# Expert gathers of a mixture-of-experts layer, made for two experts at a time from tokens split once

**Profiler page.** The page is one execution under the profiler, slowest core; times in us unless marked ns, Lnnn a source line. Parts: engine busy times, 40 slices in busy tenths (PEclk is TensorE's granted clock), DMA queues, the critical chain, the costliest instruction groups (busy, mean ns, idle before and its releaser), DMA issues.

```text
span 2233.4 us, 29567 instructions
## 1 busy us (share of the span) xinstructions
PE 1965.2 (88%) x9224; PEld 1633.4 (73%) x9224; DVE 1664.8 (75%) x2294; ACT 1143.7 (51%) x1600; POOL 36.5 (2%) x47
## 2 busy tenths in 40 slices
PE   2968999877799999999999999585779998678998
PEld 2956887656678888888888888564768877466886
DVE  7877666967498989898898989675676668566554
ACT  2434444333277777777777777424344443434443
POOL 2000000000000000000000000000000000000000
PEclk9988999876699999999999999786689998679999
DMA  7965873964189999999999999373457866435662
GB/s 266 363 204 187 263 250 121 335 201 164 57 287 339 368 337 364 336 350 354 340 362 338 366 337 368 134 248 91 134 178 260 261 209 207 112 112 160 216 208 85
DMA packets 368358, 551.03 MB, mean 247 GB/s; under 512 B 35715, under 2 KB 292998, under 8 KB 368230
## 3 DMA queue, kind: packets, MB, share of 16 engines
q1 hardware_dynamic: 353120, 542.56, 71.9%
q10 hardware_dynamic: 14278, 6.70, 2.2%
q0 software_dynamic: 832, 0.30, 0.1%
HBM read 548.38 MB, written 1.08 MB: 246 GB/s over the span
## 4 chain that ended last, share of the span: by engine, by line
PE 75%; DVE 14%; DMA 5%; issue 3%; ACT 2%; SPq 0%; ACTq 0%; POOL 0%; DVEq 0%; POOLq 0%
PE ps L381 21%; PE ps L383 21%; PE ps L382 21%; PE ps L773 2%; DVE mod_acc L1370 2%; PE ps L919 2%; DVE units_low L376 2%; DMA raw_units<-in_w_in 1%; PE ps L827 1%; PE ps L762 1%; PE ps L750 1%; DMA raw_units<-in_attn_w_qkv 1%; DVE x_tokens L1396 1%; DMA raw_units<-in_conv_w_in 1%; DVE x_normed L1395 1%
## 5 line engine op out<-in xcount | busy, mean ns | idle before, releaser
L376 DVE TENSOR_TENSOR units_low<-raw_units,units_high 128x1024 fp32r<-128x1024 f32 (+2 forms) x840 | 983.5, 1219 | 213.1 <-ACT units_high L372 207.7
L372 ACT ACTIVATE units_high<-raw_units 128x1024 fp32r<-128x1024 f32 (+2 forms) x840 | 845.3, 1057 | 355.0 <-PE ps L383 230.4
L381 PE MATMUL ps<-units_high,hT_high 128*128 128x512 f32 (+2 forms) x1592 | 636.5, 400 | 70.4 <-DVE units_low L376 30.1
L382 PE MATMUL ps<-units_low,hT_high 128*128 128x512 f32 (+2 forms) x1592 | 631.6, 397 | 0.0
L383 PE MATMUL ps<-units_high,hT_low 128*128 128x512 f32 (+2 forms) x1592 | 631.3, 397 | 0.0
L381 PEld LDWEIGHTS ps<-units_high,hT_high 128*128 128x128 f32 (+1 forms) x1592 | 306.4, 192 | 141.0 <-issue 38.1
L383 PEld LDWEIGHTS ps<-units_high,hT_low 128*128 128x128 f32 (+1 forms) x1592 | 305.3, 192 | 67.2
L382 PEld LDWEIGHTS ps<-units_low,hT_high 128*128 128x128 f32 (+1 forms) x1592 | 306.0, 192 | 65.9
L381 PE MATMUL ps<-units_high,aT_high 128*128 128x512 f32 x616 | 252.5, 410 | 0.0
L1370 DVE SCALAR_TENSOR_TENSOR mod_acc<-mod_in,silu_c,mod_acc 128x1024 f32<-128x1024 f32 x192 | 243.9, 1280 | 6.2 <-DMA mod_in<-in_mod_w 3.2
L382 PE MATMUL ps<-units_low,aT_high 128*128 128x512 f32 x616 | 242.9, 394 | 0.0
(11 more groups left out here) (229 smaller groups left out, 1570.0 us busy)
## 6 DMA issues: line engine op xcount, KB each, us to landing
raw_units<-in_moe_w_gate SPq DMA_DIRECT2D x352, 256.0 KB, 4.4
raw_units<-in_moe_w_up SPq DMA_DIRECT2D x352, 256.0 KB, 5.6
raw_units<-in_moe_w_down SPq DMA_DIRECT2D x176, 512.0 KB, 6.1
mod_in<-in_mod_w SPq DMA_DIRECT2D x96, 512.0 KB, 5.8
mod_in<-in_w_mod SPq DMA_DIRECT2D x96, 512.0 KB, 5.5
raw_units<-in_w_gu SPq DMA_DIRECT2D x176, 256.0 KB, 3.3
raw_units<-in_w_down SPq DMA_DIRECT2D x44, 512.0 KB, 4.1
raw_units<-in_w_in SPq DMA_DIRECT2D x32, 512.0 KB, 8.5
```

Of the source, the lines that this page charges most:

```text
L372: eng.activation(whi[:rows, n % H, 0:width], raw[:rows, n % R, 0:width], ACT.Copy).then_inc(f.hi, 1)
L376: eng.tensor_tensor(low[:rows, n % R, 0:width], raw[:rows, n % R, 0:width], whi[:rows, n % H, 0:width].bitcast(F32), ALU.subtract).then_in ...
L381: pe.matmul(dst, ah, bh, start=start, stop=False, **kw)
L382: pe.matmul(dst, ah, bl, start=False, stop=False, **kw)
```

**Timings so far.**

- median of 3 runs: 2230.7 us
- the profiled execution: own time / span: 2235.24 / 2233.4 us
- TensorE busy (matmul): 1965.2 us, 88% of the span
- VectorE / ScalarE busy: 1664.8 us, 75% / 1143.7 us, 51%
- chain that ended last: TensorE 75%, VectorE 14%, DMA 5%
- 640 to 1340 us (seven experts): VectorE waits for ScalarE's high part of a unit: 30.3 us in 56 waits
- 640 to 1340 us: the DMA queue waits for TensorE to free a slot: 213.3 us in 399 waits

**Reference program.**

```python
def swiglu(h, w_gate, w_up, w_down):
    return (jax.nn.silu(h @ w_gate) * (h @ w_up)) @ w_down

def moe_swiglu(h, w_router, w_gate, w_up, w_down):       # h (1, 256, 1024), 8 experts of 1024 x 2816
    logits = jnp.einsum('bsd,de->bse', h, w_router, preferred_element_type=jnp.float32)
    top_val, top_idx = lax.top_k(logits, TOP_K)           # TOP_K = 2
    top_w = jax.nn.softmax(top_val, axis=-1)
    gates = jnp.sum(jax.nn.one_hot(top_idx, N_EXPERTS, dtype=jnp.float32) * top_w[..., None],
                    axis=-2).astype(h.dtype)
    out = jnp.zeros_like(h)
    for e in range(N_EXPERTS):
        out = out + gates[..., e:e + 1] * swiglu(h, w_gate[e], w_up[e], w_down[e])
    return out
```

**Patch.** After the router's logits are under way, the tokens are split once into tokens_high (ScalarE) and tokens_low (VectorE), both fp32r. The one-hot matrices of two experts stand side by side, 256 columns, also fp32r. A gather is made in two halves of four chunks; each half is 16 matmuls of 256 columns, 8 for the high part into two PSUM banks and 8 for the low part into two others, and the two parts are copied out by ScalarE and VectorE, each waiting for the matmuls alone. In the second expert of a pair the first half stands behind the last transposes, the second half between the last two down steps. The loops of all engines run over pairs, with two experts in their bodies.

```diff
-    hot = ex("gather_hot", [P, T, P])
+    hot = ex("gather_hot", [P, T, 2, P], F32R)
+    tokh = ex("tokens_high", [P, T, D], F32R)
+    tokl = ex("tokens_low", [P, T, D], F32R)
...
-        def gather(value):
-
-            pe.wait_ge(s_hot, value)
-            for c in range(DC):
-                for t in range(T):
-                    last = pe.matmul(ps[:, 2 + c // 4, (c % 4) * P:(c % 4 + 1) * P], xn[:, t, c * P:(c + 1) * P],
-                                     hot[:, t, :], start=t == 0, stop=t == T - 1)
+        def gather(half, high, rest):
+
+            for tok, bank in ((tokh, high), (tokl, rest)):
+                for i in range(4):
+                    c = 4 * half + i
+                    for t in range(T):
+                        last = pe.matmul(ps[:, bank + i // 2, (i % 2) * S:(i % 2 + 1) * S],
+                                         tok[:, t, c * P:(c + 1) * P], hot[:, t, :, :].rearrange("p a b -> p (a b)"),
+                                         start=t == 0, stop=t == T - 1)
             last.then_inc(s_gat, 1)
...
         pe.wait_ge(s_hbe, 2)
-        gather(1)
+        pe.wait_ge(s_hbl, 2)
+        pe.wait_ge(s_hot, 1)
         pe.wait_ge(s_mga, 4)
-
-        def expert(it):
+        gather(0, 0, 4)
+        gather(1, 2, 6)
+
+        def expert(pair, sub):
+            it = 2 * pair + sub
+
+            def gather_first():
+                pe.wait_ge(s_hot, pair + 2)
+                gather(0, 2, 4)
+
+            def gather_second():
+                pe.wait_ge(s_xeh, 2 * pair + 3)
+                pe.wait_ge(s_xel, 2 * pair + 3)
+                gather(1, 2, 4)
...
-            swiglu(fa, N_MOE, STEPS, 1, it, first=[(s_xel, it + 1), (fa.act, STEPS + STEPS * it)],
-                   hooks={("after_T", 1): scat0, ("after_T", 2): scat1, ("after_T", 3): hot_T,
-                          ("before_T", STEPS): lambda: gather(it + 2)})
-
-        with pe.Fori(0, E) as it:
-            expert(it)
+            hooks = {("after_T", 1): scat0, ("after_T", 2): scat1, ("after_T", 3): hot_T}
+            if sub == 1:
+                hooks["after_T", STEPS] = gather_first
+                hooks["after_T", STEPS + 1] = gather_second
+            swiglu(fa, N_MOE, STEPS, 1, it, column=sub * P, hooks=hooks,
+                   first=[(s_xeh, 2 * pair + 2), (s_xel, 2 * pair + 2), (fa.act, STEPS + STEPS * it)])
+
+        with pe.Fori(0, E // 2) as it:
+            for sub in range(2):
+                expert(it, sub)
...
-        def xe_high(v):
-            ac.wait_ge(s_gat, v)
-            ac.activation(hTh[:, 0:DC, 0:P], ps[:, 2:4, :].rearrange("p a (c s) -> p (a c) s", c=4), ACT.Copy)\
-                .then_inc(s_xeh, 1)
+        def xe_high(half, gathered, bank):
+            ac.wait_ge(s_gat, gathered)
+            ac.activation(hTh[:, 4 * half:4 * half + 4, :].rearrange("p a s -> p (a s)"),
+                          ps[:, bank:bank + 2, :].rearrange("p a b -> p (a b)"), ACT.Copy).then_inc(s_xeh, 1)
...
             def gathered():
-                xe_high(it + 2)
+                xe_high(0, 2 * pair + 3, 2)
+                xe_high(1, 2 * pair + 4, 2)
 
             ac.activation(small[:, 127:128], ident[:, 0:1], ACT.Silu)
-            swiglu(fa, N_MOE, STEPS, 1, it, hooks={3: hotT_out, STEPS: gathered}, opening=lambda: y_high(it))
+            swiglu(fa, N_MOE, STEPS, 1, it, hooks={3: hotT_out, STEPS: gathered} if sub else {3: hotT_out},
+                   opening=lambda: y_high(it))
...
+        for t in range(T):
+            ve.wait_ge(s_hbe, t + 1)
+            ve.tensor_tensor(tokl[:, t, :], ps[:, 2 * t:2 * t + 2, :].rearrange("p a b -> p (a b)"),
+                             tokh[:, t, :].bitcast(F32), ALU.subtract).then_inc(s_hbl, 1)
         ve.wait_ge(s_lg, 1)
...
         for t in range(T):
-            last = ve.tensor_scalar(hot[:, t, :], table[:, C_IO:C_IO + P], rank[:, t, 0:1], None, ALU.is_equal)
+            for sub in range(2):
+                last = ve.tensor_scalar(hot[:, t, sub, :], table[:, C_IO:C_IO + P], rank[:, t, sub:sub + 1], None,
+                                        ALU.is_equal)
         last.then_inc(s_hot, 1)
 
-        def xe_low(v):
-            ve.wait_ge(s_xeh, v)
-            ve.tensor_tensor(hTl[:, 0:DC, 0:P], ps[:, 2:4, :].rearrange("p a (c s) -> p (a c) s", c=4),
-                             hTh[:, 0:DC, 0:P].bitcast(F32), ALU.subtract).then_inc(s_xel, 1)
+        def xe_low(half, gathered, bank):
+            ve.wait_ge(s_gat, gathered)
+            ve.tensor_copy(hTl[:, 4 * half:4 * half + 4, :].rearrange("p a s -> p (a s)"),
+                           ps[:, bank:bank + 2, :].rearrange("p a b -> p (a b)")).then_inc(s_xel, 1)
...
+            hooks = {1: lambda: add_scattered(0, 1 + 2 * it), 2: lambda: add_scattered(1, 2 + 2 * it),
+                     3: next_hot if sub else gate_now}
+            if sub:
+                hooks[STEPS] = lambda: (xe_low(0, 2 * pair + 3, 4), xe_low(1, 2 * pair + 4, 4))
```

More of the change, by code:

```diff
@@ L229, in build @@
     yl = ex("y_low", [P, D], F32R)
-    hot = ex("gather_hot", [P, T, P])
+    hot = ex("gather_hot", [P, T, 2, P], F32R)
+    tokh = ex("tokens_high", [P, T, D], F32R)
+    tokl = ex("tokens_low", [P, T, D], F32R)
     hotT = ex("scatter_hot", [P, S], F32R)
     hf = ex("hT_whole", [P, DC, S])
-    rank = ex("ranks", [P, T, 2 * E + 1])
+    rank = ex("ranks", [P, T, 2 * E + 2])
     gts = ex("gates", [P, T, 2 * E])
-    now = ex("rank_gate_now", [P, 2, T])
+    now = ex("rank_gate_now", [P, 3, T])
     rt = ex("router_tmp", [P, 16, T, E])
@@ L298, in build @@
     s_rw, s_rwh, s_rws = sem("router_in_s"), sem("router_high_s"), sem("router_split_s")
-    s_hb, s_hbe = sem("h_back_in_psum"), sem("h_tokens_ready")
+    s_hb, s_hbe, s_hbl = sem("h_back_in_psum"), sem("h_tokens_high"), sem("h_tokens_split")
     s_lg, s_le, s_lex, s_msk, s_rk, s_flag = (sem(n) for n in (
@@ L484, in experts_pass @@
                   ffn_source(wg[bass.ds(e * D, D), :], wu[bass.ds(e * D, D), :], wd[bass.ds(e * F, F), :]), it)
-        with sp.Fori(0, E) as it:
-            experts_pass(it, it)
+        with sp.Fori(0, E // 2) as it:
+            for sub in range(2):
+                experts_pass(2 * it + sub, 2 * it + sub)
         sp.wait_ge(s_flag, 1)
@@ L490, in _ @@
         with sp.If(more > 0):
-            with sp.Fori(E, 2 * E) as it:
-                experts_pass(it, it - E)
+            with sp.Fori(E // 2, E) as it:
+                for sub in range(2):
+                    experts_pass(2 * it + sub, 2 * it + (sub - E))
         with sp.Else():
@@ L791, in y_transposes, with swiglu @@
                 last.then_inc(s_yTp, 1)
-        def swiglu(f, n0, step0, tiles, it=0, first=(), hooks=None, gate=None):
+        def swiglu(f, n0, step0, tiles, it=0, first=(), hooks=None, gate=None, column=0):
             units, steps = FFN_UNITS * it, STEPS * it
@@ L810, in swiglu @@
                                 k = 2 * u + kk
+                                at = column + t * P
                                 last = product(pe, ps[:, gu_bank(j, tiles) + t, :],
-                                               hTh[:, k, t * P:(t + 1) * P], hTl[:, k, t * P:(t + 1) * P],
+                                               hTh[:, k, at:at + P], hTl[:, k, at:at + P],
                                                whi[:, n % H, kk * 512:(kk + 1) * 512],
@@ L948, in hot_T @@
                 for t in range(T):
-                    last = pe.transpose(ps[:, 7, t * P:(t + 1) * P], hot[:, t, :], ident)
+                    last = pe.transpose(ps[:, 7, t * P:(t + 1) * P], hot[:, t, sub, :].bitcast(F32), ident)
                 last.then_inc(s_hTp, 1)
-            swiglu(fa, N_MOE, STEPS, 1, it, first=[(s_xel, it + 1), (fa.act, STEPS + STEPS * it)],
-                   hooks={("after_T", 1): scat0, ("after_T", 2): scat1, ("after_T", 3): hot_T,
-                          ("before_T", STEPS): lambda: gather(it + 2)})
-        with pe.Fori(0, E) as it:
-            expert(it)
+            hooks = {("after_T", 1): scat0, ("after_T", 2): scat1, ("after_T", 3): hot_T}
[5 more added lines that the diff above has]
+        with pe.Fori(0, E // 2) as it:
+            for sub in range(2):
+                expert(it, sub)
         pe.wait_ge(s_flag, 1)
@@ L960, in _ @@
         with pe.If(more > 0):
-            with pe.Fori(E, 2 * E) as it:
-                expert(it)
+            with pe.Fori(E // 2, E) as it:
+                for sub in range(2):
+                    expert(it, sub)
         with pe.Else():
@@ L965, in _ @@
         done = E + E * more
-        pe.wait_ge(s_xel, done + 1)
+        pe.wait_ge(s_xeh, E + 2 + E * more)
+        pe.wait_ge(s_xel, E + 2 + E * more)
         scatter(0, done + 1, 1 + 2 * done)
@@ L1212, in _ @@
         for t in range(T):
-            ac.activation(xn[:, t, :], ps[:, 2 * t:2 * t + 2, :].rearrange("p a b -> p (a b)"), ACT.Copy)\
```

(63 more changed lines are left out.)

**Forecast.** The prediction took TensorE as the bound while the experts run and summed -13.4 (gathers) + 6.9 (stalls) + 1 (first gather) = -5.5 us, giving 2225 us, between 2216 and 2236.

**Outcome.** New time over old: 1.0089, so slower.

The changed kernel takes 2252.35 us, the median of 6 runs (2249.68 to 2255.31), beside 2232.94 us for 6 runs of the kernel before: ratio 1.0089, 95% interval 1.0068 to 1.011. It is 19.4 us slower. Its profiled execution took 2254.61 us with a span of 2252.8 us.

What follows compares the result with a forecast made beforehand.

Steps and rivals of the forecast that it cites:

- The saving of TensorE's work: Gathers at expert boundaries: four larger ones at 3.8 us replace eight, cutting TensorE's work by 4 x (7.14 - 3.8) = 13.4 us.
- The stall at a pair boundary: Between expert pairs: one down step (2.8 us) covers about 5.1 us of chain; TensorE stalls 2.3 us three times, 6.9 us.
- the placement's share: The 2.3 us stall per pair boundary forecast because the gather's second half stands behind the first down step.
- The first gather: Exposed gather, 5.75 us long: two more one-hot operations before it and perhaps a longer run, +1 us.
- The token split on VectorE: VectorE's split of the tokens falls into a wait for the router and costs nothing.
- The way to a slower kernel: Clock drops after new stalls, 256-column matmuls stretch to 0.19 us; gathers save only 4 us, near 2243 us; slower: chance 0.09.
- The prediction's rival forecast: The slower case at pair stalls and gathers: low clock plus unhidden weight loads, near 2243 us; chance of slower 0.09.

**Why the prediction was wrong.**

**The main cause.** The kernel became slower because the expert loops now hold two experts per turn, and at the jump back ScalarE, VectorE and TensorE each stand still for microseconds. In the kernel before, doubling one loop alone, gather untouched, cost +0.95% for ScalarE, +0.63% for VectorE and +0.39% for TensorE. In the changed kernel, whose own ratio was 1.0089, writing all three loops out gave 2225.84 us, ratio 0.9957. Without the longer loops the changed kernel is faster than the old one; the loops cost 26.5 us by the medians, more than twice what was gained. The kernel before with its own loops written out was not run, so how much of the 0.43% belongs to the gather alone is not measured; its TensorE waited for nothing between 640 and 1340 us.

**What the jump waits for.** With ScalarE's or VectorE's loop doubled alone, one instruction queue carried 52 packets instead of 37 between 640 and 1340 us; with TensorE's doubled alone, another carried 31 instead of 3. TensorE's body of one expert thus ran almost without code being fetched, and its body of two has code fetched again each turn. The other queue carries about five packets per expert in the kernel before as well, and the trace does not say for which engine; a doubled loop adds about five at each jump. In the run with ScalarE's loop doubled alone two packets of this queue fall into each of ScalarE's three idle stretches (one at the same place in the kernel before), and likewise in VectorE's run; in TensorE's run a packet comes about 1 us ahead of the stall. That the engines wait for these packets is the likely reading, but no row names a packet as what ended a wait. Packets alone are not the cost: with all three loops written out there were still 26 and 43, without the stalls. The Trainium skill, page "Runtime: NRT & Kernel Launch", section "Instruction fetch mechanics", states that an engine keeps only two lines of code, reads ahead in sequence, and stalls on a taken branch to code outside them. The traces agree: 6.28 us of idle time at ScalarE's jump, none at this place when its loop was written out. At which length of body the fetch begins was not tried, and SyncE's loop, doubled too, was not tested alone.

**The saving of TensorE's work, forecast 13.4 us: right.** The 256-column matmuls of the in-loop gathers start 0.12 us apart, as reckoned for hidden weight loads; a gather for two experts takes 3.83 us where two old ones took 7.14, so four save 13.2 us.

**The stall at a pair boundary, forecast 2.3 us three times: this step failed.** It was counted as the chain from the copy of the second half to the next expert's first unit, less the one down step that covers it. The durations in that chain held. The jump to the loop's head, which also lies in it, does not stand in the sum and so was put at nothing; the old loop had shown no gap there, but its body was half as long. Measured: 8.30, 7.81 and 8.19 us, 24.3 in all, against 6.9. With ScalarE's loop written out they were 4.3 to 4.9 us, with VectorE's as well 3.1 to 3.5, with TensorE's as well 0.71. This last is below 2.3 partly because the compiler then loads the activation table once instead of at every turn, 1.28 us less in the chain: 0.71 + 1.28 = 2.0. So the placement's share was sized fairly, and was not the trouble.

**The first gather, forecast +1 us: small, as said.** It took 5.76 us against 5.75, after 0.79 us of one-hot operations against 0.40; counted from the transposes ahead of the router's logits it started 0.5 us later than before. The token split on VectorE, forecast to cost nothing, did so: it took 2.36 us, and VectorE still waited 6.55 us for the logits behind it.

**The tail, not forecast.** In the kernel before, ScalarE's last copy of the expert sum started 0.1 us after TensorE's last matmul, at 1414.04; in the changed kernel it started at 1435.12, 1.5 us after, with "issue" named ahead of it. Only one down step is left to hide ScalarE's way from the last gather copy to this one, past the loop's end and the test for a second pass. With all three loops written out this copy still came 1.1 us after TensorE's last matmul, so most of the delay is not the loop's.

**The way to a slower kernel, in part right.** The prediction's rival forecast, 2243 us, had TensorE's clock drop after each stall, together with 256-column matmuls stretched to 0.19 us. The stretching did not come to the in-loop gathers; the low clock did. Behind a stall of 8.30 us (granted clock 0.50) seven matmuls of 512 columns took 3.1 us, from 827.00 to 830.11, instead of 1.6; three boundaries like that cost about 4.5 us.

**The sum.** The saving, the stalls, the low clock, the tail and the first gather: -13.2 + 24.3 + 4.5 + 1.4 + 0.5 = +17.5 us. From the transposes ahead of the router's logits to ScalarE's last copy of the expert sum the traces have 827.8 us before (586.25 to 1414.04) and 845.8 us after (589.34 to 1435.12), +18.0; the medians differ by 19.4. The rest is within what runs of one kernel differ by.

**What to carry to other kernels.**

Doubling the body of a hardware loop was here a change with a price of its own. Price the jump back on every engine that runs the loop, and look for what covers it there, before counting what the body saves. Test it by doubling one engine's loop with nothing else changed, or by writing loops out. In a profile, look at the first instruction behind a loop's head: idle time put down to "issue", or to a releaser that had long been done, together with more packets on the instruction queues, is how that price looked here.

**What the runs showed of the hardware that was not expected.**

- TensorE pays for the jump too: with ScalarE's and VectorE's loops written out it was idle 3.1 to 3.5 us, though the unit that its next matmul reads was ready about 3 us before it started. With its own loop written out as well the stall was 0.71 us.
- The prices of several engines do not add: alone they were 18.8, 12.5 and 7.5 us in the kernel before (sum 38.8), while in the changed kernel, where all three are doubled, writing out all three gained 2252.35 - 2225.84 = 26.5 us, measured in separate sets of runs. The engines stand still side by side, and removing the longest uncovers the next.
- A loop also decides how often ScalarE reloads its function table. The trace counts 8 loads in 600 to 1445 us with eight turns, 4 with four turns, 1 with the loop written out. The Trainium skill, page "ScalarE activation tables: per-element evaluation and per-set limits", section "Table sets in the compiler and the runtime", says that table loads are placed per block of code; these counts agree.
